# Regrouped input loads, parameter transposes moved forward and a product moved ahead of the dt chain, in the start-up of a decoder trunk

**Profiler page.** The page is one execution under the profiler, slowest core; times in us unless marked ns, Lnnn a source line. Parts: engine busy times, 40 slices in busy tenths (PEclk is TensorE's granted clock), DMA queues, the critical chain, the costliest instruction groups (busy, mean ns, idle before and its releaser), DMA issues.

```text
span 3163.4 us, 46615 instructions
## 1 busy us (share of the span) xinstructions
PE 2982.6 (94%) x17791; PEld 2735.8 (86%) x17791; DVE 1414.1 (45%) x2828; ACT 739.7 (23%) x1680; POOL 772.5 (24%) x535
## 2 busy tenths in 40 slices
PE   7989999999999999999999997999979999999997
PEld 6978997898889888998989994447979999999997
DVE  5584567546764766122232323326673222222235
ACT  4322133213312331222222322211330000000003
POOL 3222222322222222312121210012222223222232
PEclk9999999999999999999999998999989999999999
DMA  5524343333333342221221316773201111111111
GB/s 172 172 92 149 95 129 91 123 116 117 117 96 129 109 145 68 84 57 48 64 67 50 81 43 195 251 233 129 71 27 52 41 47 42 47 47 41 48 51 61
DMA packets 328076, 300.28 MB, mean 95 GB/s; under 512 B 25520, under 2 KB 295392, under 8 KB 326280
## 3 DMA queue, kind: packets, MB, share of 16 engines
q1 hardware_dynamic: 243576, 240.95, 24.7%
q10 hardware_dynamic: 84296, 56.40, 6.0%
HBM read 248.66 MB, written 102.39 MB: 111 GB/s over the span
## 4 chain that ended last, share of the span: by engine, by line
PE 87%; DVE 7%; issue 2%; DMA 2%; ACT 1%; POOL 0%; ACTq 0%; DVEq 0%; SPq 0%; POOLq 0%
PE ps L1979 23%; PE ps L1980 22%; PE ps L1981 22%; DVE ssde L1504 3%; PE ps L2124 2%; PE ps L2360 2%; PE ps L2238 2%; PE ps L2259 2%; PE ps L2306 1%; PE ps L2131 1%; PE ps L2130 1%; PE ps L2176 1%; PE ps L2173 1%; PE ps L2250 1%; DVE rs L1602 1%
## 5 line engine op out<-in xcount | busy, mean ns | idle before, releaser
L1979 PE MATMUL ps<-hH,wH 128*128 128x368 f32 (+1 forms) x2208 | 744.8, 337 | 6.1 <-issue 3.9
L1980 PE MATMUL ps<-hL,wH 128*128 128x368 f32 (+1 forms) x2208 | 726.3, 329 | 0.0
L1981 PE MATMUL ps<-hH,wL 128*128 128x368 f32 (+1 forms) x2208 | 726.2, 329 | 0.0
L723 POOL CAST wH<-wraw 128x1024 fp32r<-128x1024 f32 (+1 forms) x181 | 190.4, 1052 | 1646.6 <-PE ps L1981 1297.5
L1979 PEld LDWEIGHTS ps<-hH,wH 128*128 128x128 f32 x2208 | 418.7, 190 | 46.4 <-issue 40.4
L725 POOL TENSOR_TENSOR wL<-wraw,wH 128x1024 fp32r<-128x1024 f32 (+1 forms) x181 | 438.3, 2421 | 14.5
L1980 PEld LDWEIGHTS ps<-hL,wH 128*128 128x128 f32 x2208 | 418.8, 190 | 0.0
L1981 PEld LDWEIGHTS ps<-hH,wL 128*128 128x128 f32 x2208 | 418.2, 189 | 0.0
L1979 PE MATMUL ps<-mH,wH 128*128 128x368 f32 (+1 forms) x1128 | 372.0, 330 | 12.7 <-DVE mL L1853 7.7
L1980 PE MATMUL ps<-mL,wH 128*128 128x368 f32 (+1 forms) x1128 | 370.5, 328 | 0.0
L1981 PE MATMUL ps<-mH,wL 128*128 128x368 f32 (+1 forms) x1128 | 370.3, 328 | 0.0
(11 more groups left out here) (360 smaller groups left out, 4613.1 us busy)
## 6 DMA issues: line engine op xcount, KB each, us to landing
wraw<-in_w_in_dram SPq DMA_DIRECT2D x92, 512.0 KB, 3.8
wraw<-in_w_up_dram SPq DMA_DIRECT2D x44, 512.0 KB, 3.8
ssdcr<-cum_scr ACTq DMA_DIRECT2D x32, 512.0 KB, 4.9
out_dram<-in_cache_kv_w_dram SPq DMA_DIRECT2D x16, 960.0 KB, 5.5
smkraw<-in_cache_kv_w_dram SPq DMA_DIRECT2D x45, 256.0 KB, 6.8
wraw<-in_w_down_dram SPq DMA_DIRECT2D x22, 512.0 KB, 3.6
smkraw<-in_cache_kv_w_dram SPq DMA_DIRECT2D x9, 1024.0 KB, 5.9
smvraw<-in_cache_kv_w_dram SPq DMA_DIRECT2D x35, 256.0 KB
```

Source lines behind the costliest of these rows:

```text
L723: pool.tensor_copy(hi, a).then_inc(w_hi, 1)
L1979: pe.matmul(dst, hi, cols(mH[:, k, :], c), start=k == 0, stop=False)
L1980: pe.matmul(dst, hi, cols(mL[:, k, :], c), start=False, stop=False)
L1981: last = pe.matmul(dst, lo, cols(mH[:, k, :], c), start=False, stop=k == kt - 1)
```

**Timings so far.**

- median of 3 runs: 3173.41 us
- lowest and highest: 3165.16 and 3173.55 us
- the profiled execution: 3165.16 us, span 3163.4 us
- TensorE busy: 2982.6 us, 94%
- VectorE, ScalarE, GpSimd busy: 45%, 23%, 24%
- TensorE busy at 0 to 20, 20 to 40, 40 to 60, 60 to 80 us: 8.00, 14.85, 17.36, 17.19 us
- TensorE busy at 80 to 100 us: 20.00 us
- store of `acc8` (4352 KB): issued at 49.48 us, landed 12.8 us later

**Task.**

```python
h = rmsnorm(x, p['pre_mix_norm'])
u = h @ p['w_in']
qkv, z, xbc, dt_raw, gate_raw = split_in(u)
...
dt = jax.nn.softplus(dt_raw.astype(jnp.float32) + p['dt_bias'].astype(jnp.float32))
a = -jnp.exp(p['a_log'].astype(jnp.float32)).reshape(SSD_GROUPS, SSD_HEADS_PER_GROUP)
...
cum = jnp.cumsum(dtc * a, axis=1)        # in each chunk of the scan
```

**Change tried.** The input tiles come in groups of 2, 3 and 3 where they came in groups of 1, 2, 3 and 2 (the last one with the sample tokens). The parameter job "p" goes from behind the seventh normalised tile to behind the second; its last transpose goes to another bank and no longer waits for the first part of dt, and VectorE evacuates it in its fourth step where it did so in its ninth. ScalarE issues the store of `ccd` in its loop, and not behind it. GpSimd's fill of `acc8` no longer waits for the twelfth step of VectorE's dt chain. The first product goes by one part ahead of `chain_turn` and by two behind it; before, two parts stood behind `chain_turn` and one behind `chain_rows`.

```diff
-        SEQ_JOBS = [("r", 0)] + [job for i in range(1, NT + 1) for job in (("r", i), ("x", i - 1))] + [("x", NT)]
-        SEQ_JOBS.insert(SEQ_JOBS.index(("x", 6)) + 1, ("p", 0))
+        SEQ_JOBS = [("r", 0), ("r", 1), ("x", 0), ("r", 2), ("x", 1), ("p", 0)]
+        SEQ_JOBS += [job for i in range(3, NT + 1) for job in (("r", i), ("x", i - 1))] + [("x", NT)]
...
-        XG = [0, 1, 1, 2, 2, 2, 3, 3, 3]
+        XG = [0, 0, 1, 1, 1, 2, 2, 2, 2]
...
-            sp.dma_start(xin[:, 0, :], x_prompt[0, 0:P]).then_inc(x_in[0], 16)
+            sp.dma_start(xin[:, 0:2, :], x_prompt[0, 0:2 * P].rearrange("(i p) d -> p i d", p=P)).then_inc(x_in[0], 16)
             sp.dma_start(wrow0[:, :], pre_mix_norm.partition_broadcast(P).rearrange("p a d -> p (a d)")).then_inc(col_in, 16)
-            sp.dma_start(xin[:, 1:3, :], x_prompt[0, P:3 * P].rearrange("(i p) d -> p i d", p=P)).then_inc(x_in[1], 16)
-            sp.dma_start(xin[:, 3:6, :], x_prompt[0, 3 * P:6 * P].rearrange("(i p) d -> p i d", p=P)).then_inc(x_in[2], 16)
+            sp.dma_start(xin[:, 2:5, :], x_prompt[0, 2 * P:5 * P].rearrange("(i p) d -> p i d", p=P)).then_inc(x_in[1], 16)
             sp.dma_start(wraw[0][:, 0:KD * SH].rearrange("p (k n) -> p k n", k=KD), win[:, :, DT0:DT0 + SH]).then_inc(raw_in[0], 16)
-            sp.dma_start(xin[:, 6:8, :], x_prompt[0, 6 * P:8 * P].rearrange("(i p) d -> p i d", p=P)).then_inc(x_in[3], 16)
-            sp.dma_start(xins[:, :], x_sample.rearrange("b s d -> (b s) d")).then_inc(x_in[3], 16)
+            sp.dma_start(xin[:, 5:8, :], x_prompt[0, 5 * P:8 * P].rearrange("(i p) d -> p i d", p=P)).then_inc(x_in[2], 16)
+            sp.dma_start(xins[:, :], x_sample.rearrange("b s d -> (b s) d")).then_inc(x_in[2], 16)
...
             pool.wait_ge(scr_out, 16)
-            pool.wait_ge(dt_dve, 12)
             pool.memset(acc8[:, :, :], 0.0).then_inc(acc_zero, 1)
...
+                if i == 4:
+                    act.wait_ge(par_out, 3)
+                    act.dma_start(cc_scr, ccd[:, :, :]).then_inc(cc_out, 16)
                 if i in (5, 8):
                     dt_part((i - 5) // 3)
-            act.wait_ge(par_out, 3)
-            act.dma_start(cc_scr, ccd[:, :, :]).then_inc(cc_out, 16)
...
-                dve.tensor_copy(nrm[:, :], A[4][:, 400:448]).then_inc(par_out, 1)
+                dve.tensor_copy(nrm[:, :], G[2][:, 400:448]).then_inc(par_out, 1)
...
-                    if i == NT:
+                    if i == 3:
                         params()
...
-                pe.wait_ge(dt_act, 1)
-                pe.transpose(A[4][:, 400:448], rows48[:, :], ident[0:48, 0:48]).then_inc(xt_ps, 1)
+                pe.transpose(G[2][:, 400:448], rows48[:, :], ident[0:48, 0:48]).then_inc(xt_ps, 1)
...
                 elif c == 1:
-                    pe.wait_ge(dt_act, 1)
+                    pe.wait_ge(par_out, 3)
                 else:
                     pe.wait_ge(dt_act, 1)
-                    pe.wait_ge(par_out, 3)
...
+            first_tile(0, (0,))
             chain_turn()
-            first_tile(0, (0, 1))
+            first_tile(0, (1, 2))
             chain_sums()
             chain_rows()
-            first_tile(0, (2,))
```

More of the change, by code:

```diff
@@ L302, in trunk @@
         g_free = [sem(f"g_free{c}") for c in range(3)]
-        x_in = [sem(f"x_in{i}") for i in range(4)]
+        x_in = [sem(f"x_in{i}") for i in range(3)]
         cc_out, xn_ready = sem("cc_out"), sem("xn_ready")
@@ L917, in _ @@
                     src = xin[:, i, :] if i < NT else xins[:, :]
-                    act.wait_ge(x_in[XG[i]], 32 if XG[i] == 3 else 16)
+                    act.wait_ge(x_in[XG[i]], 32 if XG[i] == 2 else 16)
                     act.activation(sqj[0:r, :], src, ACT.Square, accum_out=ssq[0:r, i:i + 1]).then_inc(sq_ready, 1)
@@ L2040, in _ @@
                 elif kind == "r":
-                    pe.wait_ge(x_in[XG[i]], 32 if XG[i] == 3 else 16)
+                    pe.wait_ge(x_in[XG[i]], 32 if XG[i] == 2 else 16)
                     turn(n, xin[:, i, :] if i < NT else xins, r)
```

**Predicted.** In the start-up up to about 75 us no single engine sets the pace; afterwards TensorE is nearly full. Terms -1 + 3.2 + 2 gave about +4 us, about 3177.5 us; predicted 3177 us, range 3166 to 3186.

**Effect.** New time over old: 1.0055, so slower.

The changed kernel takes 3188.92 us (median of 5 runs, 3188.02 to 3192.55) against 3173.41 us: a ratio of 1.0055, 95% interval 1.0042 to 1.0067 (the quotient of the two medians is 1.0049). It is slower, and the time lies above the predicted range. All ratios are of fast runs: one run of 3754.25 us, at a granted clock of 0.739, of the kernel before with GpSimd's wait taken out is in none of them. The profiled execution took 3190.78 us. By its page TensorE is busy for 2997.9 us (94%) of a span of 3189.0 us, VectorE for 44%, ScalarE for 23% and GpSimd for 24%.

A forecast was written before the change was run, and what follows sets the result against it.

The forecast's parts named there:

- sized at 2 us: GpSimd's fill, started near 63 us, can hold the chain's 0.31 us scalar operation until about 70 us; half of 4 us counted.
- the prediction's own delay of 3.2 us: At the dt chain's start: one product part now ahead of its transposes delays the chain and the second tile by 3.2 us.
- The reading of the small copy: VectorE's 4-element copy took 1.78 us and ended just as GpSimd's fill did, taken as grounds that the fill can hold VectorE.
- The product part ahead of the chain: Second tile's start, behind ScalarE's copy after the chain, moves from 74.76 to about 78 us, +3.2 us.
- its own terms, 4.05 less 0.6: Ahead of the chain: one product part takes 4.05 us, of which about 0.6 us fills idle time.
- The inputs and parameters: Start-up: earlier tile 1 and transposes moved from the stage's end gain, waiting for parameters loses much; about -1 us together.
- The last parameter transfer: Start-up: the transfer issued at 15.38 us behind all tiles lands near 24 us, and the parameter transposes need it.
- The opposite outcome that was named: Start-up: parameters land earlier, VectorE's sequence gains 4 to 5 us and ends the chain earlier; about 3168 us; faster: 0.07.
- the sum: Whole kernel: inputs and parameters -1, dt chain +3.2, GpSimd's fill +2, about +4 us, so about 3177.5 us.
- whatever shifts the second tile shifts the end: From the first group on TensorE is nearly full, so a shift of its second tile shifts the kernel's end.

**Why the prediction was wrong.**

The main cause of the measured slowdown is GpSimd's fill of `acc8` with zeros, let loose from its wait for VectorE's dt chain (short operations, each waiting for the one before, that turn dt into its cumulative sums). It then runs beside the chain, and VectorE's fast operations with a single input tensor stand still until it ends. In the changed kernel the chain, from its first transposes on TensorE to the second weight tile of the SSD stage, lasts 27.56 us against 18.21; with the one wait put back it lasts 17.12 and the time falls from 1.0055 to 1.0030 of the kernel before; with the wait taken out of the kernel before alone, it lasts 28.66. The two other parts, each made alone, gave 1.0012 (input groups and parameter transposes) and 1.0015 (a product part ahead of the chain). By these figures the fill is the largest of three causes: 11.7 of 16.7 us at the second tile, and a little under half of the total.

- **The fill was seen but sized at 2 us; it cost 11.7 us at the second tile.** This is the step that failed: what the fill would do was right, its size was not. The prediction said that the fill, started near 63 us, could hold one scalar operation of 0.31 us until about 70 us, and counted half of 4 us. The fill did start at 63.94 us. By the prediction's own delay of 3.2 us only the third scalar operation (62.51 us before) would have met it; the first (58.84 us before) would have been over. But it came 6.7 us later, at 65.58 us, and took 5.89 us. Nor did the hold end with the fill: GpSimd's weight splits (a cast and a subtraction each) follow on it without a gap, and the remaining scalar and two-tensor operations waited for those (1.03, 1.17 and 2.33 us in place of 0.31, 0.46 and 0.31). From the first scalar operation to the end of `du`, the product that TensorE's sums wait for, it took 15.08 us in place of 5.95. That is 9.13 of the 10.44 us by which the wait put back shortens the chain. The rest lies behind `du`: TensorE had stood idle for 8.04 us, its granted clock had fallen to 0.50, and the chain's sums and row transposes ran at 1.2 GHz. The later start is not what made the hold costly: with the wait alone taken out of the kernel before, the fill held only the third scalar operation, for 7.16 us, the weight split behind it held two more, and the chain grew by 10.45 us.
- **The reading of the small copy was right.** A copy of 128 x 4 elements that took 1.78 us, and ended as a fill of 7.36 us did, was the mark of this in the profile before. With the fill elsewhere it takes 0.17 us. In the same profile a two-tensor operation ran under the fill in 0.46 us, so the form of the operation mattered; written with two tensors, the chain's three scalar operations took 0.46 us each under a fill, and the chain 17.11 us.
- **The Trainium skill agrees.** The Trainium skill, "SBUF — State Buffer", section "Who interferes with whom", has VectorE and GpSimd share one pair of ports as an exclusive lock, which VectorE wants in its two-port modes (open to some copies and scalar operations between places in SBUF) and, against a GpSimd operation that reads SBUF, with two SBUF inputs. By that rule a fill, which only writes, holds the 0.31 us operations, if they run in such a mode, and not the two-tensor ones, and a weight split holds both: the traces show 5.89 and 0.46 us under the fill, and 2.48 us for a two-tensor operation under a split.
- **The product part ahead of the chain was near at the second tile, but not in its steps.** Predicted was +3.2 us there (its own terms, 4.05 less 0.6, give 3.45). Moved alone, it let the chain start 3.69 us later and made it 1.13 us shorter, which was not foreseen: +2.56 us (77.32 against 74.76). Not foreseen either was the idle time of 5.27 us that it leaves in TensorE ahead of the second tile (2.19 before): behind it the granted clock is 0.50 from 76 to 80 us, and the tile's first 12 products take some 1.7 us more. The ratio of 1.0015 (1.0004 to 1.0027), some 4.8 us, fits both together. The changed kernel with the wait put back starts its second tile at half clock as well, so this loss is not the fill's.
- **The inputs and parameters had the wrong sign.** Predicted -1 us; changed alone they put the second tile 2.91 us later (77.67 us), ratio 1.0012 (1.0003 to 1.0022). The last parameter transfer was there at 24 us, as said, but TensorE waited 4.35 to 4.99 us for it. With them changed alone, the first of the three dt products came 6.85 us later (33.64 against 26.79), the third 4.40 us later and the chain 3.07: taking the transposes from the end of the stage gave back only a part. The input groups and the parameter transposes were not run apart, so that the wait is the cause is not tested.
- **The opposite outcome that was named, an earlier chain by 4 to 5 us, did not come**: the chain starts 7.36 us later in the changed kernel.

In the terms of the sum: at the second tile -1 + 3.2 + 2 = 4.2 us were forecast, and 2.9 + 2.6 + 11.7 = 17.2 were measured by the single parts (the 11.7 from the changed kernel with and without the wait), beside 16.7 in the changed kernel itself. The medians differ by 15.5 us. That whatever shifts the second tile shifts the end holds only roughly: with the wait put back the tile came 4.98 us later than in the kernel before and the ratio is 1.0030 (9.5 us); with the wait alone taken out of the kernel before it came 9.47 us later and the ratio is 1.0023 (7.3 us). The two profiled spans differ by 25.6 us; of the 9 us of it that arise behind the second tile, the half clock up to 96 us makes a small part (the first 15 or so matrix products come at steps near 0.31 us, not 0.17, about 2 us), and the rest is not explained here: single executions of the kernel before lay between 3161.89 and 3183.29 us.

**What to carry to other kernels.**

Before a wait is taken out on one of VectorE and GpSimd, look at what the other does at that time, and of which form its operations are: a fill of 7.36 us that costs little behind a chain of short dependent operations stretched that chain by 10.4 us when it ran beside it. In a profile, a tiny operation with a long duration that ends when an operation on the other engine ends is the sign, and everything that follows on the same engine without a gap counts too. When a hold is possible, size it in full, up to the end of the fill and of the work queued behind it, and give the doubt a chance instead of halving the time. And look at what an added delay leaves idle: behind 5.27 us of idle time TensorE began its second tile at half clock.

**What the runs showed of the hardware.**

- What a fill holds goes by the form of the operation: a comparison of a 128 x 288 tensor with a constant took 7.16 us under a fill, and the slower form with two tensors (0.46 us, where the fast one takes 0.31 alone) was not held at all. A single input alone is not the mark: a copy of 128 x 288 between places in SBUF that takes 0.45 us by itself took 0.45 us under the fill of the kernel before, too. A reciprocal took 1.95 us beside a weight split, as it did alone.
- In the kernel before without the wait, the fill started at 61.17 us and the operation that it held for 7.16 us at 61.53, 0.36 us behind it.
- In an idle time of 8.04 us of TensorE (72.7 to 80.7 us) its granted clock fell to half, and it stayed there from 76 to 96 us, through the chain's sums and row transposes, a second idle time of 5.27 us and the first 4.5 us of the second tile. An idle time of 5.27 us, in the kernel before with one product part moved ahead of the chain, also led to half the clock (0.50 from 76 to 80 us); behind one of 2.19 us, in the kernel before, it was 1.00.
